# A two-layer diffusion backbone on one core: loads, sums and low parts moved in the first feed-forward stage

### What does this kernel compute?

```python
def rmsnorm(x, g):
    y = x * lax.rsqrt(jnp.mean(x * x, axis=-1, keepdims=True) + EPS)
    return y * g

def swiglu(h, w1, w3, w2):
    return (jax.nn.silu(h @ w1) * (h @ w3)) @ w2

for i in range(DEPTH):
    m_l = silu(c) @ w_mod[i] + b_mod[i]          # 6 sections of 1024
    sh1, sc1, g1, sh2, sc2, g2 = split(m_l, 6)   # the same from c_ctx for the context
    a = rmsnorm(x, norm_mix_g[i]) * (1 + sc1) + sh1
    x = x + g1 * mixer(a)
    f = rmsnorm(x, norm_ffn_g[i]) * (1 + sc2) + sh2
    x = x + g2 * swiglu(f, w1[i], w3[i], w2[i])
return rmsnorm(x, final_norm_g)
```

### Which lines change?

Five things change, all in the first feed-forward stage or at its end. The low parts of S2 and S4 pieces go from VectorE to GpSimd, which then makes all of them. The modulation pieces of the slot ahead of a w2 group are issued right behind the first of that group's four loads, and no longer behind the loads of the next unit. The low parts of the first rows, and the first half section, move from ahead of the unit loop on VectorE into its steps 1, 2 and 4. In the norm that follows the stage, VectorE adds the squares of feature tiles 0 to 6 only; TensorE multiplies that sum by the ones matrix in the middle of the last w2 tile and adds tile 7's squares with matmuls of their own. The wait of a w2 tile on the copied first product now covers one unit more, for its first two tiles only.

```diff
-BY_DVE = ("S2", "S4")
+BY_DVE = ()
...
                         for n in range(4):
                             half_load(u + (n,), ffn_w2[0, rows_, 256 * n:256 * (n + 1)])
+                            if n == 0:
+                                section_pieces(4 * pairs[-1] + 6 if u[1] else 8)
                     else:
...
                         m = 2 * u[1] + (u[0] == "w3")
-                        section_pieces(2 * m + 2)
-                section_pieces(46)
+                        if m not in (3, 6, 10, 14, 18):
+                            section_pieces(2 * m + 2)
...
                 q = ("stat", n)
-                duo_wait(q)
+                if n != 2:
+                    duo_wait(q)
...
+                if n == 2:
+                    pe.wait_ge(squared, SQUARED[n] + 5)
+                    pe.matmul(tile_out(duo(q), 0, 1, CTX), ones[:], sq[1][:, 1, LAT:TOK], start=False, stop=True,
+                              skip_group_check=True).then_inc(ctx_summed, 1)
+                    pe.matmul(tile_out(duo(q), 0, 0, LAT)[:, 0:HL], ones[:], sq[1][:, 1, 0:HL], start=False, stop=False,
+                              skip_group_check=True)
+                    pe.wait_ge(squared, SQUARED[n + 1])
+                    done(pe.matmul(tile_out(duo(q), 0, 0, LAT)[:, HL:LAT], ones[:], sq[1][:, 1, HL:LAT], start=False,
+                                   stop=True, skip_group_check=True))
+                    return
                 pe.wait_ge(summed, 4 * n + 4)
-                total = sqsum_ffn if n == 2 else sqsum
...
+            def seven_sums():
+
+                q = ("stat", 2)
+                duo_wait(q)
+                pe.wait_ge(summed, 12)
+                for part, s, w in BOTH[::-1]:
+                    pe.matmul(tile_out(duo(q), 0, part, w), ones[:], sqsum_ffn[:, s:s + w], start=True, stop=False,
+                              skip_group_check=True)
...
-                if W1_BEFORE[("w2", group)]:
-                    pe.wait_ge(c11_taken, W1_BEFORE[("w2", group)])
+                before = W1_BEFORE[("w2", group)] + (t > 0 and UNITS[UNITS.index(("w2", group)) - 1][0] == "w1")
+                if t < 2 and before:
+                    pe.wait_ge(c11_taken, before)
...
                         down_tile(group, t, range(4), 1, slice(HL, HT)).then_inc(tile_done, 1)
-                        mm = down_tile(group, t, range(4), 1, slice(0, HL))
+                        down_tile(group, t, range(2), 1, slice(0, HL))
+                        seven_sums()
+                        mm = down_tile(group, t, range(2, 4), 1, slice(0, HL))
...
-                    if t in (1, 3, 5):
-                        add_squares(2, t // 2, BOTH)
+                    if t in (1, 3, 5, 6):
+                        add_squares(2, (t + 1) // 2 - (t < 6), BOTH)
...
                 add_down(5, t, 1, slice(0, 2)).then_inc(tile_added, 1)
-                add_squares(2, 3, BOTH)
...
-                row_low(0, 0)
-                row_low(0, 1)
-                half_section(6, 0)
                 g = 0
...
+                        if g in (1, 2):
+                            row_low(0, g - 1)
+                        elif g == 4:
+                            half_section(6, 0)
```

More of the change, by code:

```diff
@@ L861, in norm_sums @@
                     return
+                if n == 2:
[8 more added lines that the diff above has]
+                    return
                 pe.wait_ge(summed, 4 * n + 4)
-                total = sqsum_ffn if n == 2 else sqsum
                 for part, s, w in parts[::-1]:
-                    mm = pe.matmul(tile_out(duo(q), 0, part, w), ones[:], total[:, s:s + w], start=True,
+                    mm = pe.matmul(tile_out(duo(q), 0, part, w), ones[:], sqsum[:, s:s + w], start=True,
                                    stop=part > 0, skip_group_check=True)
@@ L869, in norm_sums @@
                 pe.wait_ge(squared, SQUARED[n + 1])
-                s = HL if n == 2 else 0
-                done(pe.matmul(tile_out(duo(q), 0, 0, LAT)[:, s:LAT], ones[:], sq[1][:, 1, s:LAT], start=False, stop=True,
+                done(pe.matmul(tile_out(duo(q), 0, 0, LAT), ones[:], sq[1][:, 1, 0:LAT], start=False, stop=True,
                                skip_group_check=True))
+            def seven_sums():
[5 more added lines that the diff above has]
+                              skip_group_check=True)
             def x_turn(i):
@@ L1856, in add_squares @@
                 width = parts[-1][1] + parts[-1][2]
-                dve.wait_ge(squared, SQUARED[norm] + n + (2 if n == 3 else 1))
+                dve.wait_ge(squared, SQUARED[norm] + n + (2 if n == 3 and norm != 2 else 1))
                 both = sq[n % 2]
@@ L1866, in add_squares @@
                     if norm == 2:
-                        terms.append((total[:, 0:HL], both[:, 1], 0, HL))
+                        terms = terms[0:1]
                 for i, (before, term, s, e) in enumerate(terms):
```

### What did one profiled run look like?

The page is one execution under the profiler, slowest core; times in us unless marked ns, Lnnn a source line. Parts: engine busy times, 40 slices in busy tenths (PEclk is TensorE's granted clock), DMA queues, the critical chain, the costliest instruction groups (busy, mean ns, idle before and its releaser), DMA issues. The chain is left out here.

```text
span 1697.5 us, 23318 instructions
## 1 busy us (share of the span) xinstructions
PE 1581.4 (93%) x9786; PEld 1381.6 (81%) x9786; DVE 804.5 (47%) x1027; ACT 606.7 (36%) x790; POOL 609.1 (36%) x453
## 2 busy tenths in 40 slices
PE   6999999989898899799797999799988999999997
PEld 4879797877787899799797999688867788888886
DVE  4543344342684636346363465859988321121122
ACT  4434333231342313223132233477774411222222
POOL 2131221212132424334243343344475354454443
PEclk8999999999998999899898999999999999999999
DMA  9333424223124334333332242122122223233322
GB/s 335 94 100 100 115 63 124 75 75 100 50 63 112 102 85 114 86 93 107 96 109 82 75 130 69 50 75 73 55 72 81 93 92 98 86 98 100 99 81 81
DMA packets 200348, 160.69 MB, mean 95 GB/s; under 512 B 7234, under 2 KB 193972, under 8 KB 200244
## 3 DMA queue, kind: packets, MB, share of 16 engines
q1 hardware_dynamic: 199856, 159.08, 31.2%
q10 hardware_dynamic: 388, 0.12, 0.0%
HBM read 157.08 MB, written 2.10 MB: 94 GB/s over the span
## 5 line engine op out<-in xcount | busy, mean ns | idle before, releaser
L688 POOL TENSOR_TENSOR w_lo<-raw,w_hi 128x512 fp32r<-128x512 f32 x264 | 373.0, 1445 | 668.6 <-ACT w_hi L1359 668.6
L757 PE MATMUL duo<-a_hi,w_hi 128*128 128x512 f32 (+1 forms) x944 | 300.0, 366 | 22.8 <-DVE a_lo L1955 15.7
L763 PE MATMUL duo<-a_hi,w_lo 128*128 128x512 f32 (+1 forms) x944 | 296.8, 363 | 0.0
L760 PE MATMUL duo<-a_lo,w_hi 128*128 128x512 f32 (+1 forms) x944 | 296.3, 362 | 0.0
L700 POOL TENSOR_TENSOR ring_lo<-raw_quarter,ring_hi 128x512 fp32r<-128x512 f32 (+1 forms) x108 | 142.0, 1318 | 248.5 <-ACT ring_hi L1615 248.5
L757 PEld LDWEIGHTS duo<-a_hi,w_hi 128*128 128x128 f32 x944 | 161.3, 192 | 59.3 <-issue 27.7
L1359 ACT ACTIVATE w_hi<-raw 128x2048 fp32r<-128x2048 f32 x66 | 126.2, 1913 | 225.0 <-PE duo L763 219.3
L760 PEld LDWEIGHTS duo<-a_lo,w_hi 128*128 128x128 f32 x944 | 160.1, 191 | 28.0
L763 PEld LDWEIGHTS duo<-a_hi,w_lo 128*128 128x128 f32 x944 | 160.0, 191 | 27.8
L1615 ACT ACTIVATE ring_hi<-raw_quarter 128x512 fp32r<-128x512 f32 (+1 forms) x108 | 65.7, 610 | 177.5 <-PE duo L1175 135.0
L2301 DVE SCALAR_TENSOR_TENSOR xres<-duo,mod,xres 128x512 f32<-128x512 f32 (+1 forms) x97 | 55.1, 609 | 143.4 <-PE duo L1175 143.3
(11 more groups left out here) (356 smaller groups left out, 3267.8 us busy)
## 6 DMA issues: line engine op xcount, KB each, us to landing
mod_ring<-in_w_mod_dram SPq DMA_DIRECT2D x80, 512.0 KB, 5.5
raw<-in_ffn_w_dram SPq DMA_DIRECT2D x64, 512.0 KB, 4.4
raw_quarter<-in_ffn_w_dram SPq DMA_DIRECT2D x60, 512.0 KB, 3.8
raw<-in_gla_w_in_dram SPq DMA_DIRECT2D x24, 512.0 KB, 4.6
mod_start<-in_w_mod_dram SPq DMA_DIRECT2D x8, 1024.0 KB, 12.7
raw<-in_lru_w_in_dram SPq DMA_DIRECT2D x16, 512.0 KB, 4.6
raw<-in_gla_w_out_dram SPq DMA_DIRECT2D x8, 512.0 KB, 5.0
raw<-in_lru_w_out_dram SPq DMA_DIRECT2D x8, 512.0 KB, 4.0
```

What stands on the lines that cost most here:

```text
L688: pool.tensor_tensor(w_lo[b][:, k:k + 2], raw[b][:, k:k + 2], w_hi[b][:, k:k + 2].bitcast(F32), ALU.subtract).then_inc(lo_ready, 1)
L757: pe.matmul(tile_out(ps, t, part, n), wh, act_hi[:, k, s:s + n], start=opens, stop=False, skip_group_check=True)
L760: pe.matmul(tile_out(ps, t, part, n), wh, act_lo[:, k, s:s + n], start=False, stop=False, skip_group_check=True)
L763: mm = pe.matmul(tile_out(ps, t, part, n), wl, act_hi[:, k, s:s + n], start=False, stop=last, skip_group_check=True)
```

### What were the times without the change?

| What | Value |
| --- | --- |
| median time of 3 executions | 1701.33 us (1698.62 to 1703.01) |
| profiled execution: time, span | 1699.44 us, 1697.5 us |
| TensorE busy in the span | 1581.4 us (93%) |
| VectorE, ScalarE, GpSimd busy | 804.5, 606.7, 609.1 us (47%, 36%, 36%) |
| mean granted TensorE clock | 0.971 of full speed |
| a `mod_ring` load from issue to landing, median | 5.5 us |
| TensorE idle at L828 for `mod_ring` loads, 560 to 1030 us | 36.1 us in 8 waits |

### What happened to the run time?

The edit saved 3.6% of the run time.

The changed kernel takes 1639.6 us (median of 4 runs, 1636.74 to 1641.61) beside 1702.17 us for the kernel before (4 runs, 1698.62 to 1703.09): a ratio of 0.9635 with a 95% interval of 0.9613 to 0.9656.

What follows compares the result with a forecast made beforehand. The prediction took TensorE to bound the stage, with 43.1 us of waits for modulation pieces. It summed 1701 - 43 (those waits) - 2 (squares) - 1 (gate) + 4 (new waits) = 1659 us, range 1649 to 1674.

Steps and rivals of the forecast that it cites:

- The chain of reasons: Slots ahead of w2 groups: modulation pieces queue behind the next unit's loads; moving them removes nearly all of 43.1 us.
- The step that failed: TensorE's ten waits for modulation pieces: 43 us subtracted from 1701 us, as nearly all of their 43.1 us.
- The smaller terms: Beside the modulation waits: 2 us off for summed squares, 1 off for the gate, 4 added for new waits.
- Terms of the wrong sign: New TensorE waits: 2 us for weights from GpSimd, 2 us for the second pair's late rows over five groups.
- the allowance: 4 us added for new TensorE waits, 2 for weights and 2 for late rows once TensorE runs straight into w2.
- The norm: Norm behind the stage: the 2.6 us wait for summed squares mostly goes, entered as 2 us gained.
- The rival: GpSimd's in-order queue becomes the limit, its added 56 us all exposed: about 1714 us; slower by over 0.3%: chance 0.02.

### Why the forecast fell short

**What happened.** The loads that were moved made the kernel faster, by more than the waits that they ended. The kernel before with this part of the change alone took 1644.7 us beside 1700.4, a gain of 55.7 of the 62 us. The trace of before held 43.1 us of TensorE's waits for these loads. Most of the rest is the clock: during each wait TensorE's granted clock fell to 0.50, the 1.2 GHz level, and the matmuls behind it started 0.32 us apart in place of 0.17 until the 2.4 GHz level was granted again. When TensorE was given useless matmuls to work through the waits, with every load as before, the clock stayed at 1.00 and the kernel became 6.3 us faster at the medians, 9.4 us in the stage of its trace, though it did more and 6.2 us of the waits stayed idle. Per full group of units the loads alone saved 10.90 us, of which 8.73 were idle time and 2.17 were not; all but 0.1 of these 2.17 lie in the first 6 us behind the wait, where the clock had fallen. Four groups give 8.7 us. Behind the first wait w2 and the unit after it took 555.49 - 519.69 = 35.80 us before and 550.46 - 517.49 = 32.97 with the wait worked through, another 2.8. Together that is 11 to 12 us for the clock, counted in the traces.

**The chain of reasons was right.** The forecast said that the modulation pieces of the slot ahead of a w2 group stood behind the next unit's loads, that those waited for the group's own pieces to be split, and that the move would take away nearly all of 43.1 us. It took all of it: no such wait is left in the trace after, and with the loads alone put back 42.1 us of it return.

**The step that failed: the sum took a wait as worth its idle time.** 43 us were entered for the waits and nothing for what follows them; with the loads alone moved this term measured 55.7. The trace of the kernel before shows why: from 492 to 926 us, the stages with these waits, the clock was 0.86 to 0.95, and from 926 to 1026 us, with the end of the last slow stretch alone, 0.99. A group's wait with 8.7 us of idle time cost 10.9. The Trainium skill describes this on its page TensorE: Matmul & The Clock Gate, in the section on HAM oscillation: a wait for a load between stretches of matmuls lets the engine's clock drop, so that the next stretch starts at half speed. The trace agrees, with 0.50 right behind the wait and 1.00 with the wait worked through. The 12.7 us between 43 and 55.7 are most of the 19 by which the forecast of 1659 us missed. The smaller terms make up the rest: they were entered as a loss of 1 us in all, and the step from the loads alone (1644.7 us) to the whole change (1639.6) is a gain of 5.

**Terms of the wrong sign.** 4 us were added for new waits, half of them for weights from GpSimd and half for rows that would come late to w2. GpSimd made TensorE wait for 0.5 us in all, and no wait for rows was found. The forecast's reason was sound (1.4 us for a low part against 2.05 us for a piece of twelve matmuls), and the allowance was not needed. Instead there was a gain: with everything but the loads the kernel took 1695.8 us, 4.6 less than before. Of that, 3 to 4 us lie in the unit ahead of the first w2 group (15.9 us in place of 19.8 in these two traces), where TensorE no longer waits 2.3 us for a VectorE that is busy with the first rows, nor runs slowly for 1.5 us behind that wait; the forecast allowed 1. It is the failed step once more: a wait was entered without the slow matmuls behind it. Some 0.5 us lie in each full group: 98.02 us with the loads alone moved, 97.54 after the whole change. That this is due to the low parts moved off VectorE is argued, not shown: no run moved them alone.

**The norm.** 2 us were counted for the squares summed on TensorE. The wait on the sum fell from 2.6 to 1.2 us, but the sums now stand inside the last w2 tile, and its end comes later by about as much. From the last modulation slot to the first normed tile the two ways took 41.8 and 41.6 us at full clock, 43.2 and 43.25 at the lower one. The gain is nil.

**The rival.** Had GpSimd's queue become the limit, the kernel would have taken about 1714 us. The 0.5 us of waiting for it shows that it is not near that.

**The account.** In the two profiles the stage, from the norm's first sum to the last modulation slot, went from 1024.69 - 446.09 = 578.6 us to 962.17 - 445.45 = 516.7, 61.9 less. The loads alone give 967.22 - 445.31 = 521.9, so 56.7 fall to them: 43.1 of waits, 11 to 12 of clock behind these, and about 2 in the unit ahead of the first w2 group, which took 19.8 us before and 17.7 with the loads moved. There the wait for the gate was 0.6 us shorter, and the clock, which fell behind it before, did not (1.5 us). How far those 2 us are due to the loads is open: with the waits worked through, and the loads as before, the same unit took 20.5. The other parts give the remaining 5.2: 1.2 in that unit, some 0.5 in each of five groups, and 1.5 in the norm ahead of the units, which took 44.2 to 45.7 us in the six traces in no order that the change explains. The spans differ by 58.5 us only: the norm's stretch was 1.5 us longer, and the part behind it, which the change does not touch, took 633.6 us in place of 631.0. In six traces it took 631.0 to 634.6, and where a stretch of half clock fell in it differed from trace to trace; the medians of the times, 62 us apart, are the better measure.

### What carries over to other kernels?

A wait of TensorE for a load is to be entered with the slow matmuls behind it: the granted clock of the stage, read beside the wait, tells whether there are any. A load that is issued in program order takes over the waits of every load ahead of it, so before adding buffers it is worth looking for an earlier place in the queue, behind a load whose buffer comes free early. And work moved to another engine at a higher price (1.40 us for 0.82) costs next to nothing (here one wait of 0.5 us) as long as that engine stays ahead of the one that sets the end.

### What did the runs show of the hardware?

Useless work can make a kernel faster: 220 more matmuls in the waits took 6.3 us off the time, since they kept the granted clock at 1.00 where it had been 0.50 behind the wait. And the same four fp32 matmuls behind the same idle 2.64 us ran in 1.53 us in one trace and in 2.90 in another, so a difference of one or two microseconds behind a short wait is not to be put down to a change of the code before a second trace shows it.
